# Eight-core hybrid encoder: the first segment's weights in mixer and MLP slots, input casts on VectorE, norm statistics a tile ahead, norm rows held for a segment

### Which function is being tuned?

```python
def layer_norm(x, g, b):
    mu = xf.mean(-1, keepdims=True)
    var = jnp.square(xf - mu).mean(-1, keepdims=True)
    return ((xf - mu) * lax.rsqrt(var + LN_EPS) * g + b)
...
def hybrid_mixer(x, w_in, b_gate, w_conv, hn_g, w_pool, pool_scale, w_out):
    u = x @ w_in
    qk = jax.nn.silu(causal_conv(u[..., OFF_Q:OFF_V], w_conv))
    ...
    gates = (u[..., OFF_G:OFF_O] + b_gate)
    h = mlstm_chunkwise(q, k, v, i_pre, f_pre)
    h = ((h - mu) * lax.rsqrt(var + LN_EPS)) * hn_g
    y_m = jax.nn.sigmoid(u[..., OFF_O:OFF_P]) * h
    y_p = multiscale_pool(u[..., OFF_P:D_IN], w_pool, pool_scale)
    return jnp.concatenate([y_m, y_p], axis=-1) @ w_out

def squared_relu_mlp(x, w1, w2):
    return jnp.square(jax.nn.relu(x @ w1)) @ w2

def reference(x, ...):
    for l in range(DEPTH):
        mix = hybrid_mixer(x, w_in[l], b_gate[l], w_conv[l], hn_g[l], w_pool[l], pool_scale[l], w_out[l])
        x = layer_norm(ALPHA * x + mix, ln1_g[l], ln1_b[l])
        x = layer_norm(ALPHA * x + squared_relu_mlp(x, w_ff1[l], w_ff2[l]), ln2_g[l], ln2_b[l])
    return x
```

### What was edited?

At the start the five input-projection tiles of the first segment are issued together, in the order o, q, p, k, v: o and q into the mixer slots, k, p and v into the three MLP slots, which get their first MLP tiles when the first segment's `proj` 7, `pool` 3 and `v` 3 are done. Only the first four tiles of x are loaded at once; the other twelve, and the first norm rows, follow the gates' small transfers of the first segment. The parameter loads move from the SP queue to ScalarE's. The casts of x go to VectorE, alternating between two buffers. In the first segment the pooling steps move ahead of the chunk loop, among the convolutions. In every segment the gate steps are placed later, and `oo` and `dc` of a chunk come ahead of `ht` of the chunk before. The statistics of a norm tile are computed before the application of the tile before it. The scheduler takes up another norm only when the fourth tile of the current one is done, and the scale and the shift are loaded separately, each after its last reader. The scheduler's own figures change too, so the order of the steps can differ everywhere.

```diff
+ROWS_US = 7.0
+GT_AT = (1, 2, 4)
+X_AT = (13.0, 46.0, 56.0, 66.0)
+M_AT = (15.0, 20.0, 32.0, 38.0, 26.0)
...
-    add(("gate", 0), ("o", 0), ("o", 1), ("o", 2), ("o", 3), ("gt0", 0), ("proj", 0), ("gt1", 0), ("proj", 1), ("gt2", 0))
+    first = (l, s) == (0, 0)
+    add(("gate", 0), ("o", 0), ("o", 1), ("o", 2), ("o", 3), ("proj", 0), ("proj", 1), ("gt0", 0))
     for t in range(8):
         if 0 < t < 7:
             add(("proj", t + 1))
         add(("conv", t))
-        if t == 0:
-            add(("gt3", 0))
-    add(("ktr", 0), ("v", 0), ("s", 0), ("pool", 0))
+        if t in GT_AT:
+            add(("gt%d" % (GT_AT.index(t) + 1), 0))
+        if first and t % 2 == 0:
+            add(("pool", t // 2))
+        if first and t % 2 == 1:
+            add(("pmap", t // 2))
+    add(("ktr", 0), ("v", 0), ("s", 0))
+    if not first:
+        add(("pool", 0))
     for c in range(4):
         if c < 3:
             add(("ktr", c + 1), ("v", c + 1))
+        add(("oo", c), ("dc", c))
         if c:
             add(("ht", c - 1))
-        add(("oo", c), ("dc", c))
         if c < 3:
-            add(("s", c + 1), ("pool", c + 1))
-        add(("hn", c), ("pmap", c))
+            add(("s", c + 1))
+            if not first:
+                add(("pool", c + 1))
+        add(("hn", c))
+        if not first:
+            add(("pmap", c))
     add(("outp", 0), ("outp", 1), ("outp", 2), ("ht", 3))
     add(*(("outp", c) for c in range(3, 8)))
     return w
...
-        w += [Want("lns%d" % which, l, s, c, -1), Want("lna%d" % which, l, s, c, -2 if last else -1)]
+        if c == 0:
+            w.append(Want("lns%d" % which, l, s, 0, -1))
+        if c < 3:
+            w.append(Want("lns%d" % which, l, s, c + 1, -1))
+        w.append(Want("lna%d" % which, l, s, c, -2 if last else -1))
         if not last:
             w.append(Want("tr%d" % which, l, s, c, -1))
...
-        return [("ACT", 1.1, [], 0)]
+        n = s * 4 + i - 2
+        return [("DVE", 1.1, [("tr0", 0, n // 4, n % 4, "PE")] if n >= 0 else [], 0)]
...
+def m_slot(i):
+
+    if i < 5:
+        return (("m", 0), ("m", 1), ("f", 0), ("f", 2), ("f", 1))[i]
+    return "m", (i + 1) % MRING
+
+
+def m_use(i):
+
+    return 0 if i < 5 else (i - 5) // MRING + 1
+
+
+def m_next(x):
+
+    return "f" if (x.l, x.s) == (0, 0) and (x.kind, x.i) in (("proj", 7), ("v", 3), ("pool", 3)) else "m"
...
-    landed = {"f": [12.0 + 8.0 * i for i in range(FRING)], "m": [12.0, 20.0]}
+    landed = {"f": [], "m": list(M_AT)}
+    rows, rows_i, rows_used = None, 3, 0.0
...
-        return need_time(deps)
+        t = need_time(deps)
+        if t is not None and x.kind == "cast0":
+            t = max(t, X_AT[x.s])
+        if t is not None and x.kind in ("lna1", "lna2") and rows not in (None, (x.kind, x.l)):
+            if rows_i < 3:
+                return None
+            t = max(t, rows_used + ROWS_US)
+        return t
...
-                landed["m"].append(free["DMA"] + DMA_LAT)
+                landed[m_next(x)].append(free["DMA"] + DMA_LAT)
...
+            if x.kind in ("lna1", "lna2") and eng == "DVE":
+                if rows not in (None, (x.kind, x.l)):
+                    t = max(t, rows_used + ROWS_US)
+                rows, rows_i, rows_used = (x.kind, x.l), x.i, t + us
...
             if x.kind == "oo":
                 for bk in bks:
-                    bank_free[bk] = free[eng] + 2.5
+                    bank_free[bk] = math.inf
         if x.kind == "hn":
             ob = [bk for st in reversed(steps[-60:]) if st.kind == "oo" and st.i == x.i for bk, u in st.banks][:2]
             for bk in ob:
-                bank_free[bk] = max(bank_free[bk], free["ACT"])
+                bank_free[bk] = free["ACT"]
...
-                    e.dma_start(out=MR[i % MRING][:, :, :], in_=mt[i]).then_inc(m_landed[i % MRING], 16)
+                    ring, j = m_slot(i)
+                    if ring == "m":
+                        e.dma_start(out=MR[j][:, :, :], in_=mt[i]).then_inc(m_landed[j], 16)
+                    else:
+                        e.dma_start(out=FR[j][:, :, :], in_=mt[i]).then_inc(f_landed[j], 16)
...
+            fill_m(0)
             fill_gw(0)
-            while nm < MRING:
+            for nm in (1, 4, 2, 3):
                 fill_m(nm)
-                nm += 1
-            fill_wp(0)
-            while nf < FRING:
-                fill_f(nf)
-                nf += 1
+            nm = 5
             e.memset(ONESR[:], 1.0).then_inc(consts_made, 1)
...
             q.wait_ge(consts_made, 22)
+            fill_wp(0)
...
                 if (kind, i) in M_LAST:
                     done(q, kind, l, s, i)
-                    fill_m(nm)
-                    nm += 1
+                    if g == 0 and (kind, i) in (("proj", 7), ("v", 3), ("pool", 3)):
+                        fill_f(nf)
+                        nf += 1
+                    else:
+                        fill_m(nm)
+                        nm += 1
...
             load_x(0)
-            e.dma_start(out=PRMS[0:4 * L, 0, :], in_=hn_g_d.rearrange("l (h c) -> (l h) c", c=128)).then_inc(prm_landed, 16)
-            e.dma_start(out=PRMS[4 * L:8 * L, 0, :], in_=pool_scale_d.rearrange("l (h c) -> (l h) c", c=128)).then_inc(prm_landed, 16)
-            e.dma_start(out=PRMS[0:32 * L, 1, :], in_=w_conv_d.rearrange("l j (k c) -> (l j k) c", c=128)).then_inc(prm_landed, 16)
-            with nc.allow_non_contiguous_dma(reason="tiny bias"):
-                e.dma_start(out=BG[0:8, 0:L], in_=b_gate_d.rearrange("l g -> g l")).then_inc(prm_landed, 16)
-            for s in range(1, NSEG):
-                load_x(s)
-            q.wait_ge(consts_made, 22)
-            load_rows(0)
...
+                    if g == 0:
+                        for xs in range(1, NSEG):
+                            load_x(xs)
+                        q.wait_ge(consts_made, 22)
+                        load_g(0)
+                        load_b(0)
...
                     if last_of_run[r] == (kind, l, s, i) and r + 1 < len(runs):
+                        q.wait_ge(dve_ap[w], 2 * n + 1)
+                        load_g(r + 1)
                         q.wait_ge(dve_ap[w], 2 * n + 2)
-                        load_rows(r + 1)
+                        load_b(r + 1)
...
+                ring, j = m_slot(i)
+                q.wait_ge((m_landed if ring == "m" else f_landed)[j], 16 * (m_use(i) + 1))
+                return (MR if ring == "m" else FR)[j]
 
             f_base = {}
 
             def use_f(b, qq, i):
                 n = b * 16 + qq * 4 + i
-                q.wait_ge(f_landed[n % FRING], 16 * (n // FRING + 1))
+                q.wait_ge(f_landed[n % FRING], 16 * (n // FRING + 2))
                 return FR[n % FRING]
...
-                    q.wait_ge(act_xh[w], n + 1)
-                    xh = XH[1 if w == 2 else 0]
+                    q.wait_ge(act_xh[w] if w else dve_xh0, n + 1)
+                    xh = XH[w - 1 if w else n % 2]
...
-                if kind == "cast0":
-                    n = g * 4 + i
-                    q.wait_ge(x_landed[s], 16 * 4)
-                    if n:
-                        done(q, "tr0", 0, (n - 1) // 4, (n - 1) % 4)
-                    e.activation(out=XH[0][:, :], in_=XF[:, n, :], func=AF.Identity).then_inc(act_xh[0], 1)
-                elif kind in ("lna1", "lna2"):
+                if kind in ("lna1", "lna2"):
                     w = int(kind[3])
                     n = g * 4 + i
                     if not (w == 2 and l == L - 1):
                         if n:
                             pl, ps_ = divmod((n - 1) // 4, 4)
                             done(q, "tr%d" % w, pl, ps_, (n - 1) % 4)
-                        elif w == 1:
+                        else:
...
-                if kind == "gate" and s == 0:
+                if kind == "cast0":
+                    n = g * 4 + i
+                    q.wait_ge(x_landed[s], 16 * 4)
+                    if n >= 2:
+                        done(q, "tr0", 0, (n - 2) // 4, (n - 2) % 4)
+                    e.tensor_copy(out=XH[n % 2][:, :], in_=XF[:, n, :]).then_inc(dve_xh0, 1)
+                elif kind == "gate" and s == 0:
```

More of the change, by code:

```diff
@@ L111, in parts @@
     if k == "gate":
-        return [("ACT", 0.67, ["PE"], 1), ("SP", 5.0, ["ACT"], 0)]
+        return [("ACT", 0.67, ["PE"], 1), ("SP", 8.5, ["ACT"], 0)]
     if k == "o":
@@ L190, in needs @@
     if k == "tr0":
-        return [("cast0", l, s, i, "ACT")]
+        return [("cast0", l, s, i, "DVE")]
     if k in ("tr1", "tr2"):
@@ L321, in schedule @@
         for eng, us, deps, frees in parts(x):
-            t = max([free[eng]] + [end[d if not isinstance(d, str) else key + (d,)] + SEM for d in deps])
+            t = max([free[eng], X_AT[x.s] if x.kind == "cast0" else 0.0] + [end[d if not isinstance(d, str) else key + (d,)] + SEM for d in deps])
             if eng == "POOL" and x.kind == "proj" and us > 1:
                 end[key + ("DG",)] = t + us
```

(52 more changed lines are left out.)

### Where does the old version spend its time?

One profiled execution on the slowest core, in us unless ns is written; L12 is line 12 of the kernel. 1 busy time (PEld: TensorE's weight loads), 2 busy tenths in 40 slices (PEclk: granted clock), 3 DMA queues, 4 the chain that ended last, 5 costly groups with the idle time before them and its releaser, 6 DMA issues.

```text
span 3077.8 us, 48080 instructions; the slowest of 8 cores (3062.7 to 3077.8 us)
## 1 busy us (share of the span) xinstructions
PE 2887.5 (94%) x14859; PEld 1376.0 (45%) x15154; DVE 1684.3 (55%) x3994; ACT 1047.3 (34%) x1744; POOL 796.5 (26%) x1378
## 2 busy tenths in 40 slices
PE   4589989969999999999999999999999999999996
PEld 2334444424444444444444444444444444444442
DVE  0345465554655655565656655566555655567436
ACT  4333433333432433325332343424343243322111
POOL 2232412323231233214141142412332131411001
PEclk8789999989999999999999999999999999999998
DMA  9358979875757466656666556575566556645652
GB/s 203 54 80 119 147 110 151 124 132 83 111 76 117 71 100 102 94 91 97 96 97 94 96 86 98 81 113 83 97 97 96 96 97 97 97 69 107 112 76 75
DMA packets 284367, 309.44 MB, mean 101 GB/s; under 512 B 12216, under 2 KB 275032, under 8 KB 284120
## 3 DMA queue, kind: packets, MB, share of 16 engines
q0 software_dynamic: 272512, 269.04, 59.5%
q1 hardware_dynamic: 11608, 37.31, 4.2%
HBM read 566.71 MB, written 8.65 MB: 187 GB/s over the span
## 4 chain that ended last, share of the span: by engine, by line
PE 79%; DMA 9%; DVE 4%; issue 4%; POOL 2%; ACT 1%; DVEq 0%; POOLq 0%; ACTq 0%; SPq 0%
PE PS L862 26%; PE PS L871 24%; PE PS L758 11%; PE PS L845 7%; DMA MR<-w_in 7%; PE PS L788 2%; PE PS L800 2%; DMA FR<-w_ff 2%; POOL DG L614 2%; PE PS L854 2%; PE PS L745 1%; DVE LST L1186 1%; DVE XF L1201 1%; DVE WS L1078 1%; PE PS L834 0%
## 5 line engine op out<-in xcount | busy, mean ns | idle before, releaser
L871 PE MATMUL PS<-FR,H 128*128 128x512 bf16 x4007 | 917.8, 380 | 12.6 <-DMA FR<-w_ff 5.7
L862 PE MATMUL PS<-XB,FR 128*128 128x512 bf16 x4000 | 905.6, 379 | 10.9 <-DMA FR<-w_ff 6.0
L862 PEld LDWEIGHTS PS<-XB,FR 128*128 128x128 bf16 x4096 | 397.8, 98 | 475.6 <-issue 8.1
L871 PEld LDWEIGHTS PS<-FR,H 128*128 128x128 bf16 x4096 | 396.5, 98 | 476.0 <-issue 17.5
L758 PE MATMUL PS<-XB,MR 128*128 128x512 bf16 x1988 | 484.1, 390 | 45.8 <-DMA MR<-w_in 42.2
L1210 DVE TENSOR_TENSOR H<-H 128x512 bf16<-128x512 bf16 x512 | 214.5, 425 | 472.3 <-ACT H L1000 464.7
L1223 DVE TENSOR_TENSOR XF<-XF,PS 128x512 f32<-128x512 f32 x384 | 258.3, 685 | 295.3 <-PE PS L871 294.5
L1000 ACT ACTIVATE H<-PS 128x512 bf16<-128x512 f32 x512 | 291.1, 600 | 373.9 <-PE PS L862 370.0
L614 POOL TENSOR_SCALAR DG<-IDENTB,WCVT 128x128 bf16<-128x128 bf16 x512 | 332.0, 661 | 0.3 <-issue 0.3
L758 PEld LDWEIGHTS PS<-XB,MR 128*128 128x128 bf16 x2048 | 197.0, 100 | 277.1 <-issue 71.6
L902 ACT ACTIVATE XH<-XF 128x1024 bf16<-128x1024 f32 x112 | 118.3, 1056 | 499.4 <-DVE XF L1204 499.2
(11 more groups left out here) (124 smaller groups left out, 2441.8 us busy)
## 6 DMA issues: line engine op xcount, KB each, us to landing
FR<-w_ff POOLq DMA_DIRECT2D x144, 1024.0 KB, 10.3
MR<-w_in POOLq DMA_DIRECT2D x80, 1024.0 KB, 10.1
MR<-w_out POOLq DMA_DIRECT2D x32, 1024.0 KB, 12.1
LNG<-ln_g SPq DMA_DIRECT2D x19, 512.0 KB, 4.6
LNB<-ln_b SPq DMA_DIRECT2D x19, 512.0 KB, 5.8
XF<-x SPq DMA_DIRECT2D x16, 512.0 KB, 15.6
y<-XF SPq DMA_DIRECT2D x16, 512.0 KB, 2.7
WP<-w_pool POOLq DMA_DIRECT2D x4, 128.0 KB, 8.0
```

Source lines behind the costliest of these rows:

```text
L862: ins = e.matmul(ps[:, :], lhsT=W[:, k, (j % 4) * 128:(j % 4 + 1) * 128], rhs=XB[:, k, tok], start=k == 0, stop=k == 7)
L871: ins = e.matmul(ps[:, :], lhsT=H[:, j, p:p + 128], rhs=W[:, j, :], start=j == 0, stop=j == 7)
```

### How fast was the old version?

| what | value |
|---|---|
| time, median of 3 runs | 3077.74 us (lowest 3075.41) |
| the profiled execution: its own time, its span | 3078.96 us, 3077.8 us |
| spans of the eight cores | 3062.7 to 3077.8 us |
| granted TensorE clock, mean over a core | 0.977 to 0.981 |
| busy: TensorE products, VectorE, ScalarE, GpSimd | 94%, 55%, 34%, 26% of the span |
| chain that ended last | PE 79%, DMA 9%, VectorE 4%, issue 4%, GpSimd 2% |

### What did the forecast say?

The prediction took TensorE to bound the kernel over most of its length, except at the start and at norm-row changes. It summed 48 + 18 = 66 us off 3077.7, forecasting 3011 us, range 2988 to 3042.

### Did it help?

New time over old: 0.9854, so faster.

The changed kernel took 3030.13 us, and 3033.87 us in the profiled execution; its ratio to the kernel before is 0.9854 (95% interval 0.9836 to 0.9873). That is 45 us less, where 66 were forecast. These are two of four executions; in the other two the cores of one die showed a lower granted clock, and such executions are left out of every comparison here.

What follows compares the result with a forecast made beforehand.

Steps and rivals of the forecast that it cites:

- the first segment, 48 us: Start of the kernel: tiles loaded at once, earlier casts, a shorter chunk loop and a higher clock win about 48 us.
- the waits for input-projection tiles: First segment: TensorE waits 28.7 us for weights passing through two slots one by one; nearly all should go.
- The casts: First segment: the first transposes wait 23.6 us for the casts of x; some 8 to 10 us go.
- the chunk loop: First segment: its transposes wait 14.6 us for normalised heads; moving pooling out and output products earlier wins 5 to 8 us.
- The gates' wait: First segment: TensorE waits 4.8 us for the gates; most of it should go.
- The higher granted clock: First 160 us: denser TensorE work brings a clock above 0.87 and 0.73, counted within the 48 us.
- later waits, 18 us: 160 to 1100 us: row changes at segment ends only, statistics a tile ahead, win about half of 23.9 us and some clock.
- The steady middle: Middle of the kernel: should not move, like the end, since only the order of work changes.
- The way to the other side: Norm rows: holding them makes the other norm wait, eight stalls like the 10.7 us one, some 3090 us; slower 0.04.

### Why the time lay inside the range but the gain was a third smaller

**The main cause of the outcome.** The kernel got 45 us faster (ratio 0.9854), and not over 70, because the change issues the 128 KB of pooling weights last at the start, behind four 1 MB tiles, and in the same stroke moves their first use ahead, among the convolutions. They were issued at 9.1 us and landed 68.2 us later; TensorE stood still from 42.9 to 77.5 us. With that one transfer issued ahead of the tiles, and every step in the same order, the wait was gone and the kernel took 3001.63 us, 0.9767 of the kernel before; with the first segment's pooling put back among the chunks and the weights as late as ever it took 3009.79 us, 0.9797. So it is the pair, a late landing and an early use. The DMA engines were full in the first 80 us with the weights late and with the weights early (shares of 1.01 and 1.06), so what counted was which transfer came last: with the weights early only 10.9 us of waits came back at other tiles (3.0 to 12.4 us, by core).

The Trainium skill, "DMA: Bandwidth & Descriptors", section "Two DMAs through the same engine are not ordered", says that within one queue of a DMA engine descriptors start in order, though a later one may finish writing first. The trace agrees with the order: behind four tiles the small transfer took 68.2 us to land, ahead of them 18.9 us.

The range, 2988 to 3042 us, was wide enough to hold the time without this wait having been foreseen. A gain of over 2%, to which the prediction gave 0.56, did not come; the 1.5% that came had 0.40.

**The step that failed: the first segment, 48 us.** The prediction took away the waits for input-projection tiles (28.7 us before) and set no wait against them. It listed which tiles come sooner and not which transfer comes later. As made, the change won 20.7 us by the end of the first segment (178.5 to 157.8 us on the slowest core; by the medians of the eight cores 175.4 to 157.1, 18.3 us). With the pooling weights early it won 45.7 us there, 49.0 us by the medians, close to the 48.

That closeness is partly luck, for the terms were off both ways. By the medians of the cores: with the old loading at the start (two slots, three MLP tiles ahead), pooling among the chunks and the rest of the change kept, the first segment ended at 173.2 us, 2.2 us before that of the kernel before. Loading the five tiles at once brought that to 134.1 us, 39 us where 28.7 were counted. Pooling ahead of the chunks, with the weights early, brought it to 126.4 us, another 7.8 us. The cores lie up to 9 us apart in these runs, so the small terms are rough. The casts, counted at 8 to 10 us, brought the first gate product from 27.4 to 21.9 us, 5.5 us; with the old loading only the 2.2 us in all were left by the first segment's end. For the chunk loop 5 to 8 us were counted; pooling was worth the 7.8 us, and the order within a chunk, put back in the changed kernel, 4.9 us. The gates' wait of 4.8 us went wholly. The stretch from the first key transpose to the end of the segment shrank from 77 to 46 us, but most of this is pooling work that now stands ahead of it: with pooling among the chunks it took 69 us. The higher granted clock came only in part: in the changed kernel it was 0.80 in the first 80 us, with TensorE idle through the wait, and 0.92 in the next (0.87 and 0.73 before); with the weights early it was 0.91 in both.

**The step that was right in sum and wrong in reason: later waits, 18 us.** After the first segment the change won 24.3 us (27 by the medians of the cores). TensorE's wait for normalised tiles between 160 and 1100 us fell from 23.9 to 2.8 us, where about half was to go, and its idle time in that stretch fell from 61.6 to 37.2 us. The prediction put this down to rows held for a segment, with the statistics as help. Holding the rows alone, in the kernel before, won 12 us (0.996); in the changed kernel that rule changes no step. With the order within a chunk put back, the rows still held, 28 us were lost by the ratios (0.9945), all of it in the first third of the span. With the statistics put back in turn, 37 us were lost (0.9976), half of it in the first third and the rest bit by bit. These three do not add up to the gain, and each edit makes the list scheduler set up another order; the runs show what each is worth in its surroundings, not a share of this gain, and how that share divides stays open. The order of two products and a transpose within a chunk, which the prediction priced in the first segment only, was worth more behind it; the rule on the rows, which it named as the reason, was worth nothing in the presence of the rest.

**The steady middle: nearly right.** The prediction let it stand. Between the row loads of one norm in two layers that follow each other the kernel before took 720.3 us (1360.13 to 2080.42) and the changed one 723.6 us (1287.07 to 2010.64). The 3.3 us a layer fall beside new small waits for normalised heads, 10.4 us in all over the span, 1.9 of them in the first 160 us; that they are the cause was not tried.

**The way to the other side did not come.** The feared wait for a norm that is held off shows nowhere in the trace: the longest wait for a normalised tile after 160 us is 2.0 us.

### What carries over to other kernels?

When loads are put in a new order, list for every transfer on the queue its place and its first use, the small ones too: here 128 KB at the end of the queue took back more than half of what the new start had won (25.0 of 45.7 us by the end of the first segment, 30.7 of 49.0 by the medians of the cores), and moving one line gave it back. When a program's order comes from a list scheduler, a part of a change is not worth the wait that it removes; take the part out, look whether the order changed, and time it. An engine that isn't busy (GpSimd, 26%) can still be waited for by the busy one: 3.8, 14.6 or 19.0 us here for the convolution's diagonal matrices, in three orders of the same work.

### What did the runs show of the hardware that was not expected?

A transfer of 128 KB took 18.9 us or 68.2 us to land, by its place behind larger ones on the same queue. In the changed kernel the three weight tiles in the MLP slots, behind two others on their own queue and with twelve tiles of x coming in beside them on another, had a median of 45.8 us from issue to landing, against 10.2 us for the MLP's own tiles over the span; how much of that is the queue and how much the x tiles was not tried.
